# State-space stage of a hybrid decoder: transfers on SyncE, 2 + 6 regrouping, direct term on TensorE, three gating tiles

### Which function is being tuned?

```python
def s5_mixer(x, h0_re, h0_im, a_re, a_im, log_dt, b_re, b_im, c_re, c_im, d_skip, w_glu, b_glu):
    ...   # u: x in 64 groups of 16 features; abar, bbar: discretised state matrix and input matrix
    bu_re = jnp.einsum('nlgk,gpk->nlgp', u, bbar_re)
    bu_im = jnp.einsum('nlgk,gpk->nlgp', u, bbar_im)
    ...
    _, _, hr, hi = lax.associative_scan(combine, (a_l_re, a_l_im, bu_re, bu_im), axis=1)
    y = jnp.einsum('nlgp,gkp->nlgk', hr, c_re) - jnp.einsum('nlgp,gkp->nlgk', hi, c_im)
    y = y.reshape(n, l, D_MODEL) + d_skip * x
    g = jax.nn.gelu(y)
    val, gate = jnp.split(g @ w_glu + b_glu, 2, axis=-1)
    out = val * jax.nn.sigmoid(gate)
    return out, hr[:, -1], hi[:, -1]
```

### What was edited?

All transfers of the stage but the first three loads are issued by SyncE, at the point of the weight stream where it has the two chunks behind the prepared ones in the raw buffers. The norm's tiles are regrouped in groups of 2 and 6 instead of 4 and 4, with the samples of each group copied separately. The direct term `d_skip * x` is added by a matmul into the short kernels' bank, where VectorE added it before. Around the last round's outputs, three gating tiles are walked together instead of two behind them.

```diff
+    GROUPS = [slice(0, 2), slice(2, KT)]
...
+        regroup_out(0)
+        regroup_in(0)
+        load_p(1)
+        load_rot_q(1)
+        regroup_out(1)
+        load_p(2)
+        regroup_in(1)
+        load_p(3)
+        for k in range(KT):
+            store_y(k)
+            if k + 2 < KT:
+                load_rot_q(k + 2)
+            bring_back(k)
+            if k + 4 < KT:
+                load_p(k + 4)
+        sp.wait_ge(s5n_ready, KT)
+        sp.dma_start(O["s5_s"], s5n).then_inc(s5_stored, 16)
...
+        s5_at = y5["c"] + AHEAD + RAW
+        cuts = sorted({RAW, CHUNKS, s5_at, *(e + RAW for ab in by_dve for e in ab)})
         for first, end in zip(cuts, cuts[1:]):
+            if first == s5_at:
+                s5_transfers(sp)
...
+                    if k == KT - 2:
+                        low_at(y["c"] + AHEAD)
...
+            if feeds_s5(ln):
+                p_turned(0, 0)
+                shifted(xp, 0, xp_ready)
+                shifted(xp, 1, xp_ready)
+                shifted(x, 0, x_ready)
+                shifted(x, 1, x_ready)
+                for m in (2, 3):
+                    shifted(xp, m, xp_ready)
+                    shifted(x, m, x_ready)
+                p_turned(0, 1)
+                new_samples(ln, 0)
+                for m in range(4, KT):
+                    shifted(xp, m, xp_ready)
+                    shifted(x, m, x_ready)
+                return
...
-                dve.wait_ge(x_ready, 16 * y["i"])
+                dve.memset(t0s, 0.0).then_inc(di_ready, 1)
+                dve.tensor_tensor(di, irep.unsqueeze(1).to_broadcast([32, S5T, 32]),
+                                  s5d[:].unsqueeze(2).to_broadcast([32, S5T, 32]), ALU.mult).then_inc(di_ready, 1)
                 dve.wait_ge(s5_zeroed, 3)
-                link.mark(dve.memset(t0s, 0.0))
+                dve.wait_ge(norm_ready, 16 * y["i"])
+                dve.wait_ge(x_ready, 16 * y["i"] - 2)
...
-                    dve.wait_ge(k_ready, k + 1)
-                    link.mark(dve.tensor_tensor(di, irep.unsqueeze(1).to_broadcast([32, 4, 32]),
-                                                s5d[:, 4 * k:4 * k + 4].unsqueeze(2).to_broadcast([32, 4, 32]), ALU.mult))
                     link.wait()
-                    k4 = lp[0:32, 2, :].rearrange("p (t n) -> p t n", n=P)[:, :, 0:32]
-                    dve.tensor_tensor(k4, k4, di, ALU.add).then_inc(kd_added, 1)
...
-                    link.mark(dve.tensor_copy(hb[:, :, :, 0:NS], s5s[:, :, 4 * k:4 * k + 4, :]))
...
+                    link.step(dve.tensor_copy(hb[:, :, :, 0:NS], s5s[:, :, 4 * k:4 * k + 4, :]))
...
+                        ins = pe.matmul(lp[0:32, 2, t * P:t * P + 32], irep, di[:, 4 * k + t, :], start=False, stop=True)
...
                 turn_inputs(0)
+                block_inputs(0)
                 block_kernels(0)
-                block_inputs(0)
...
+                value, gate, value1 = (c0, t0, False), (c0 + 1, t0 + 1, False), (c0 + 2, t0 + 2, True)
+                pe.wait_ge(yg_ready, KT - 1)
+                pe.wait_ge(mix_ready, y["mix"] + KT - 1)
+                pe.wait_ge(s5n_ready, KT)
+                lead([gate, value1], n0, range(4))
                 outputs(KT - 1)
-                pair(c0, t0, n0)
-                for m in range(2, 2 * KT):
+                lead([gate, value1], n0, range(4, KT - 1))
+                lead([value], n0, range(KT - 1))
+                for one in (value, gate, value1):
+                    lead([one], n0, (KT - 1,))
+                for m in range(3, 2 * KT):
                     tile(c0 + m, t0 + m)
```

More of the change, by code:

```diff
@@ L204, in trunk @@
     s5s, s5n = (rslot[:, a * D // 2:(a + 1) * D // 2].rearrange("p (a t n) -> p a t n", a=2, n=NS) for a in range(2))
-    sm = lwf[:, 2 * D:4 * D].rearrange("p (q n) -> p q n", q=2)
+    sm = lwf[:, 4 * N:4 * N + 2 * D].rearrange("p (q n) -> p q n", q=2)
     def rot_built_in(k):
@@ L241, in trunk @@
     irep = ident[0:32, 0:32]
-    di = s5v[0:32].rearrange("p a t -> p (a t)")[:, 8 * S5T:12 * S5T].rearrange("p (t c) -> p t c", c=32)
+    di = rf[0:32, 0:D].rearrange("p (t c) -> p t c", c=32)
     kT = r
@@ L316, in trunk @@
     (s5_loaded, s5_dt, s5_arg, s5_mag, s5_red, s5_sin, s5_zeroed, xp_ready, xs_stored, xr_samples, rot_built,
-     bb_built, p_built, q_built, trs_ready, pt_out, bd_ready, s_ready, k_ready, kd_added, t0_out, h_built, y_done,
+     bb_built, p_built, q_built, trs_ready, pt_out, bd_ready, s_ready, k_ready, di_ready, t0_out, h_built, y_done,
      yg_ready, ys_stored, ys_loaded, glu_done, s5n_ready, s5_stored) = (
@@ L320, in trunk @@
         """loaded dt arg mag red sin zeroed xp_ready xs_stored xr_samples rot_built
-     bb_built p_built q_built trs_ready pt_out bd_ready s_ready k_ready kd_added t0_out h_built y_done
+     bb_built p_built q_built trs_ready pt_out bd_ready s_ready k_ready di_ready t0_out h_built y_done
      yg_ready ys_stored ys_loaded glu_done n_ready stored""".split())
@@ L411, in trunk, with s5_transfers, regroup_out, regroup_in @@
     block = ctx.enter_context(nc.Block())
+    def s5_transfers(sp):
+        def regroup_out(g):
+            ks = GROUPS[g]
+            sp.wait_ge(xp_ready, ks.stop)
+            sp.dma_start(xs[ks].rearrange("k t c j b -> (t c) k (j b)"),
+                         xp[:, ks].rearrange("p k j b -> p k (j b)")).then_inc(xs_stored, 16)
+        def regroup_in(g):
+            ks = GROUPS[g]
+            sp.wait_ge(xs_stored, 16 * (g + 1))
+            sp.wait_ge(s5_zeroed, 3)
+            for j in range(BLK):
+                q = BLK - 1 - j
+                sp.dma_start(xr[32 * q:32 * q + 32, 4 * ks.start:4 * ks.stop, NS:NS + NB],
+                             xs[ks, :, :, j, :].rearrange("k t c b -> c (k t) b")).then_inc(xr_loaded[g], 16)
+        def load_p(k):
+            sp.wait_ge(pq_stored[k % 2], 32 * (k // 2 + 1))
+            if k >= 2:
+                sp.wait_ge(bd_ready, k - 1)
+            sp.dma_start(pn2[:, k % 2, :], p_dram[k]).then_inc(p_loaded[k % 2], 16)
+        def load_rot_q(k):
+            sp.wait_ge(pq_stored[k % 2], 32 * (k // 2 + 1))
+            sp.wait_ge(rot_stored[k % 3], 16 * (k // 3 + 1))
+            if k >= 2:
+                sp.wait_ge(yg_ready, k - 1)
+            sp.dma_start(rot2[:, k % 2, :], rot_dram[k]).then_inc(qr_loaded[k % 2], 16)
+            sp.dma_start(qn2[:, k % 2, :], q_dram[k]).then_inc(qr_loaded[k % 2], 16)
+        def store_y(k):
+            sp.wait_ge(yg_ready, k + 1)
+            sp.dma_start(ys[k].rearrange("t i c b -> (i c) t b"), yg).then_inc(ys_stored, 16)
+        def bring_back(k):
+            sp.wait_ge(ys_stored, 16 * (k + 1))
+            for t in range(4):
+                sp.dma_start(mixC[32 * t:32 * t + 32, k, :].rearrange("p (i b) -> p i b", i=BLK)[:, :, 0:NB],
+                             ys[k, t].rearrange("i c b -> c i b")).then_inc(ys_loaded, 16)
+        regroup_out(0)
[15 more added lines that the diff above has]
+        sp.dma_start(O["s5_s"], s5n).then_inc(s5_stored, 16)
+        sp.wait_ge(h_built, 3 * KT)
+        sp.dma_start(O["s5_p"], s5f[:]).then_inc(s5_stored, 16)
@@ L421, in _ @@
             load(n, n % RAW)
-        cuts = sorted({RAW, CHUNKS, *(e + RAW for ab in by_dve for e in ab)})
+        s5_at = y5["c"] + AHEAD + RAW
+        cuts = sorted({RAW, CHUNKS, s5_at, *(e + RAW for ab in by_dve for e in ab)})
         for first, end in zip(cuts, cuts[1:]):
+            if first == s5_at:
+                s5_transfers(sp)
             groups = (end - first) // 4
@@ L545, in _ @@
                 for m in range(KT):
-                    low_at(y["c"] + 2 * m + AHEAD)
+                    if m:
+                        low_at(y["c"] + 2 * m + AHEAD)
                     low_at(y["c"] + 2 * m + 1 + AHEAD)
@@ L621, in finish_norm @@
             kind = 2 * (ln % 2)
-            for m in range(KT):
[L623 to L648, removed]
-            act.wait_ge(s5_zeroed, 3)
[L650 to L670, removed]
+            def shifted(out, m, done, ln=ln):
+                row, shift = lw[:, NORM_ROWS[m % 4], :], lnp[:, kind + 1, y["i"], m:m + 1]
+                if out is xp:
+                    row, out = row[:, 0:NP_].rearrange("p (b j) -> p j b", j=BLK), xp[:, m]
+                else:
+                    out = out[:, m, :]
+                act.wait_ge(norm_ready, 8 * ln + m + 1)
+                act.activation(out, row, ACT.Identity, bias=shift).then_inc(done, 1)
@@ new lines, in finish_norm, with new_samples @@
+            for m in range(KT):
+                if not last:
+                    shifted(xh, m, xh_ready)
+                shifted(x, m, x_ready)
+        def new_samples(ln, g):
+            ks = GROUPS[g]
+            xr4 = xr[:].rearrange("p (k t) n -> p k t n", t=4)
+            act.wait_ge(x_ready, 8 * ln + ks.stop)
+            act.wait_ge(s5_zeroed, 3)
+            for t in range(4):
+                act.activation(xr4[0:32, ks, t, NS + NB:XW], x[32 * t:32 * t + 32, ks, NP_:N], ACT.Copy
```

(75 more changed lines are left out.)

### What does the profiler show before the change?

How to read it: one execution, slowest core, us unless ns; L and a number is a source line. 1 busy time by engine, 2 the same in 40 slices (tenths; PEclk the granted TensorE clock), 3 DMA queues, 4 the chain that set the end, 5 groups by cost and what they waited for, 6 DMA issues and landing times. The chain is left out here.

```text
span 2995.7 us, 54956 instructions
## 1 busy us (share of the span) xinstructions
PE 2796.6 (93%) x22216; PEld 2729.8 (91%) x22216; DVE 1548.5 (52%) x2304; ACT 1045.4 (35%) x1612; POOL 1037.8 (35%) x537
## 2 busy tenths in 40 slices
PE   7999799999899999999994788999999998899997
PEld 7999799999869999999994688999989998899997
DVE  4555374161327432779697935705336555471442
ACT  4555442122431342421213434212245555431222
POOL 2000454445522214544441146444440001554442
PEclk9999899999988898999996999999999999999999
DMA  4333122222343331224245522322223332232221
GB/s 156 101 101 101 59 78 92 91 91 91 112 78 126 137 130 61 95 93 144 92 162 187 176 71 71 99 97 89 95 82 115 101 101 66 65 106 91 92 91 64
DMA packets 127792, 303.26 MB, mean 101 GB/s; under 512 B 11442, under 2 KB 59186, under 8 KB 127506
## 3 DMA queue, kind: packets, MB, share of 16 engines
q1 hardware_dynamic: 56592, 206.10, 21.2%
q10 hardware_dynamic: 65922, 77.14, 8.5%
q0 software_dynamic: 5120, 17.83, 1.6%
HBM read 264.26 MB, written 36.77 MB: 100 GB/s over the span
## 5 line engine op out<-in xcount | busy, mean ns | idle before, releaser
L451 POOL TENSOR_TENSOR wl<-raw,wh 128x1024 fp32r<-128x1024 f32 x325 | 807.6, 2488 | 844.4 <-ACT wh L588 506.3
L1705 PE MATMUL lp<-xh,wh 128*128 128x260 f32 x3712 | 1074.6, 290 | 12.3 <-POOL wl L451 4.8
L1707 PE MATMUL lp<-xh,wl 128*128 128x260 f32 x3712 | 1058.5, 285 | 0.0
L1706 PE MATMUL lp<-xl,wh 128*128 128x260 f32 x3712 | 1056.3, 285 | 0.0
L1705 PEld LDWEIGHTS lp<-xh,wh 128*128 128x128 f32 x3712 | 710.0, 191 | 32.8 <-issue 20.8
L1706 PEld LDWEIGHTS lp<-xl,wh 128*128 128x128 f32 x3712 | 709.4, 191 | 0.4
L1707 PEld LDWEIGHTS lp<-xh,wl 128*128 128x128 f32 x3712 | 709.1, 191 | 0.0
L1705 PE MATMUL lp<-hh,wh 128*128 128x260 f32 x2048 | 579.4, 283 | 2.9 <-DVE r L1195 2.9
L1707 PE MATMUL lp<-hh,wl 128*128 128x260 f32 x2048 | 579.3, 283 | 0.0
L1706 PE MATMUL lp<-hl,wh 128*128 128x260 f32 x2048 | 577.5, 282 | 0.0
L1705 PEld LDWEIGHTS lp<-hh,wh 128*128 128x128 f32 x2048 | 386.2, 189 | 3.5 <-issue 3.5
(11 more groups left out here) (347 smaller groups left out, 3468.6 us busy)
## 6 DMA issues: line engine op xcount, KB each, us to landing
raw<-in_wstream SPq DMA_DIRECT2D x389, 512.0 KB, 3.4
s<-in_s_in ACTq DMA_DIRECT2D x16, 512.0 KB, 4.4
vb<-hg_v ACTq DMA_DIRECT2D x16, 512.0 KB, 4.9
out_hg_s<-s ACTq DMA_DIRECT2D x16, 512.0 KB, 3.3
pg<-in_kpages POOLq DMA_DIRECT2D x16, 512.0 KB, 5.0
pg<-in_vpages POOLq DMA_DIRECT2D x16, 512.0 KB, 5.4
s_q<-pqb ACTq DMA_DIRECT2D x8, 640.0 KB, 3.9
qn<-s_q ACTq DMA_DIRECT2D x8, 640.0 KB, 5.4
```

The source lines that it names most:

```text
L451: pool.tensor_tensor(wl[:, s, :], raw[:, r_, :], wh[:, s, :].bitcast(F32), ALU.subtract).then_inc(w_low, 1)
L1705: pe.matmul(bank(T, half), wh[:, slot, w], hi[:, k0 + k, t], start=first, stop=False)
L1706: pe.matmul(bank(T, half), wh[:, slot, w], lo[:, k0 + k, t], start=False, stop=False)
L1707: ins = pe.matmul(bank(T, half), wl[:, slot, w], hi[:, k0 + k, t], start=False, stop=last)
```

### How fast was the old version?

| what | us |
|---|---|
| median of three runs | 2995.82 |
| profiled execution, its own time | 2997.33 |
| its span | 2995.7 |
| 1596 to 1636, norm and head of the stage: TensorE / VectorE / ScalarE busy | 11.39 / 22.70 / 21.31 of 40 |
| 1636 to 1717, the rounds: TensorE / VectorE / ScalarE busy | 59.05 / 75.98 / 36.32 of 81 |
| 1717 to 1735, the last round: TensorE / VectorE / ScalarE busy | 10.75 / 10.49 / 6.13 of 18 |
| 1735 to 1755, first gating tiles: TensorE busy | 19.45 of 20 |

### What did the forecast say?

VectorE was taken to set the state-space stage's pace, ScalarE its start, with TensorE waiting for the last round behind the loop. Head 8 + loop 3 - second group 1 + tail 7 = 17 us gave 2979 us, range 2971 to 2988.

### Faster or slower?

New time over old: 0.9978, so close to no change.

The changed kernel takes 2988.52 us, the median of eight runs (2983.0 to 2990.9), against 2995.9 us for eight runs of the kernel before: ratio 0.9978, 95% interval 0.9969 to 0.9986. The medians differ by 7.4 us. The time lies just above the forecast range, and less than half of the forecast 17 us came.

A forecast was written before the change was run, and what follows sets the result against it.

The forecast's parts named there:

- Head: Ahead of the loop: two tiles in the first group and SyncE issuing bring the first rotation near 1631, 8 us less.
- Loop: VectorE's rounds: the direct term's 0.25 + 0.29 us goes, about 0.1 comes back; eight rounds of 0.35 us give 3 us.
- less 1 us for the second group: In the loop: the second group, now six tiles, has 20 us to arrive; 1 us is taken back for it.
- Tail: Behind the loop: gating tiles fill TensorE's idle 7.25 us; about 9.5 us earlier, 2.5 back for the gate's bank, 7 left.
- The danger named: In the loop: loads of rotations, q and six tiles queue behind SyncE's stores; 8 rounds cost 18 us, time 2997 us.

### Why was the prediction wrong?

The direction was right, the size was not: 17 us forecast, 7.4 us measured, 9.9 us in the stage by the two traces. **The main cause of the measured outcome: the kernel gained 10.7 us by an earlier first rotation and 5.5 us in the tail, and gave 4.65 us back in the eight rounds, which the forecast had as a gain, and 1.7 us in the last gating tiles.** The eight rounds, the loop, run from VectorE's first rotation to its last state; the tail runs from there to the product of the fourth gating tile. With the groups put back to 4 and 4 tiles alone, the first rotation came 8.3 us later and the kernel took 2997.33 us, no faster than before; with the tail put back alone it took 2995.97 us. Both gains are needed to show a difference at all.

- Head, 8 us forecast: right in mechanism, 10.7 us measured. The first fetch went out at 13.98 instead of 19.24 us after the norm's last squares, and the block inputs of the first two tiles started 4.3 us after it; 6 us were forecast for the data. The 4 us of matmuls at the low clock came as forecast (3.96).
- Loop, "eight rounds of 0.35 us give 3 us", less 1 us for the second group: the step that failed. The loop took 92.92 us instead of 88.27. The forecast's own figures for the direct term, 0.25 + 0.29 less 0.1, give 0.44 us a round and not 0.35; undisturbed rounds got shorter by 0.22 us (10.77 to 10.55), 1.8 us in all. Against it stand 5.1 us more of waiting (5.7 instead of 0.6) and 1.3 us more of collisions with GpSimd. The six tiles themselves were in time, as forecast; what was late was the load of q for the next round but one (`qn`), issued while they were in flight. It landed 9.5 us after its issue, and 3.58 us late. TensorE idled 2.68 us, ran its next outputs mostly at the low clock (4.7 us instead of 3.0), and was 1.90 us late two rounds on. With the fetch of six tiles cut in two, that first wait vanished and the loop took 88.29 us: this part is shown for the loop, while the time, 2987.35 us, stayed within the noise of the changed kernel's 2988.52. The forecast priced the bytes by when they were needed, not by what else was in flight.
- That the direct term on VectorE lay on its path was right: put back alone, it lengthened the undisturbed round by 0.35 us, the loop by 4.9 us, and the time to 2992.70 us, whose interval just overlaps that of the changed kernel. The forecast did not price the other side. The short kernels on TensorE went from 1.93 to 3.0 us, and the way from one round's last state to the end of the block inputs two rounds on became 10.87 us, beside rounds of VectorE of 10.55. The slack that TensorE had had was gone: rounds 4 to 6, behind the disturbances, took 10.66 us each on average against 10.78 before, and outputs at the low clock now cost VectorE 1.84 to 1.90 us of waiting in three traces, against 0.34 us in the trace before and 0.57 and 1.24 us with the direct term put back.
- Tail, 7 us for walking three gating tiles together around the last outputs: right in mechanism, 5.48 us measured in this trace and some 3.9 us by four traces of kernels with other parts varied. The waits were as forecast: the last outputs no longer wait 7.25 us, they take 3.0 us at the full clock, and the fourth tile waits 2.37 us for the gate's bank. But the early tiles began only at 1708.87 and ran to 1714.9 us, about as long as VectorE needed, since GpSimd's subtraction made its last write of the states late (2.08 us instead of 0.69). Nor was the clock safe: in two of those four traces the last outputs ran mostly at the low clock and took 4.7 us.
- The gating tiles behind the fourth took 1.7 us more than before, which the forecast did not have. Why is open: with the tail put back the same stretch was 85.8 us, so it is not the walk of three; with the direct term back on VectorE it was 84.1 us, as before, and nothing else that was varied moved it.
- The danger named, that each round waits 2.3 us for loads queued behind stores on SyncE, did not come. One round waited for a load, but not for its issue: rotations and `qn` of round 2 were issued within 1 us behind the store of the first outputs, and were slow on the way. Whether they shared the DMA engines with the fetch or stood behind it in SyncE's queue is not shown, since both went by that queue; with four tiles issued right behind `qn` it landed in 5.5 us. The Trainium skill, page "DMA: Bandwidth & Descriptors", section "Issuing engines are not separate DMA queues", says that transfers of all issuing engines share the same 16 DMA engines and interleave. The trace agrees as to the issuing engine: from round 3 on, with no fetch beside it, `qn` landed in 5.0 to 5.9 us from SyncE, against 4.8 to 5.9 us from ScalarE in rounds 2 to 7 before.

Still open is how much of the loop could be had with all waits gone. Cutting the fetch in three gave 91.61 us: after a low clock in the first round, round 2 waited 1.86 us for TensorE, and the `qn` of round 3 was again 1.17 us late.

### What carries over to other kernels?

Before a bound engine's work is handed to another, price the receiver's path to the next use as well: here 0.35 us a round left VectorE and 1.1 us a round came to TensorE, which had no more than that to spare. A large transfer that is itself in time can still make a smaller one late that is issued while it is in flight, so list what is under way whenever a buffer turns over just in time. Compare stages from a mark of their own in both traces: here the stage's start lay anywhere from 1598.3 to 1607.8 us in code that nobody touched, a wider spread than the 7.4 us of the change.

### What did the runs show of the hardware?

- VectorE's operations on SBUF operands wait out a GpSimd subtraction that began before them: 0.69 us became 2.02 to 2.08 us, a copy of 0.20 us 1.45 us, and the copy of 128x8 elements from `hb` 2.20 instead of 0.17 us. The rotations with one operand in PSUM that began during such a subtraction were not slowed (1.21 to 1.22 us each). The Trainium skill, page "SBUF — State Buffer", section "SBUF: two separate sides", calls the port pair that VectorE and GpSimd share an exclusive lock, held for a whole instruction; the durations agree: each slowed operation ended 0.03 to 0.56 us behind GpSimd's. One such hit cost 1.2 to 2.2 us here, so the phase of the two engines matters.
- In the loop of the changed kernel TensorE's granted clock was 1.00 from 1632.3 to 1652.2 us and again from 1663.2 to 1708 us. Between them it was 0.56 from 1652.2 to 1655.8 us, after TensorE had been busy 4.22 of 5.60 us, and 0.64 from 1658.4 to 1663.2 us, after an idle 2.68 us. The same outputs took 4.7 us instead of 3.0, the same block inputs 3.6 instead of 2.1.
- The direct term's matmuls, eight records of 32x32 in four groups between the sixteen of the short kernels, lengthened these from 1.93 to 3.0 us, though each records only some 0.2 us.
